# First loads reordered, and the turning of x moved from between the chunks into their middle

**Profile.** How to read it: one execution, slowest core, us unless ns; L and a number is a source line. 1 busy time by engine, 2 the same in 40 slices (tenths; PEclk the granted TensorE clock), 3 DMA queues, 4 the chain that set the end, 5 groups by cost and what they waited for, 6 DMA issues and landing times.

```text
span 1658.5 us, 31494 instructions
## 1 busy us (share of the span) xinstructions
PE 1642.0 (99%) x12435; PEld 1603.5 (97%) x12435; DVE 987.3 (60%) x1382; ACT 705.5 (43%) x1071; POOL 128.8 (8%) x225
## 2 busy tenths in 40 slices
PE   8999999999999999999999999999999999999998
PEld 8999999978799999999999999999999999999998
DVE  4477767566498986666884444444444444444553
ACT  4344444456653333344553434344333433333443
POOL 1122232421201100000000000000000000000000
PEclk9999999999999999999999999999999999999999
DMA  6699999687478876678558788788988787557562
GB/s 209 200 328 309 339 329 354 209 272 238 161 239 275 286 261 214 225 244 267 162 166 265 245 269 253 252 289 311 316 299 265 248 266 253 190 165 248 191 200 99
DMA packets 205832, 410.97 MB, mean 248 GB/s; under 512 B 12412, under 2 KB 108534, under 8 KB 201488
## 3 DMA queue, kind: packets, MB, share of 16 engines
q1 hardware_dynamic: 178480, 254.08, 46.9%
q10 hardware_dynamic: 8160, 91.66, 16.5%
q0 software_dynamic: 19104, 64.00, 11.4%
HBM read 403.50 MB, written 94.92 MB: 301 GB/s over the span
## 4 chain that ended last, share of the span: by engine, by line
PE 95%; DMA 3%; DVE 1%; ACT 1%; issue 0%; ACTq 0%; DVEq 0%
PE bank L1680 93%; DMA raw<-in_w_ffn_out_dram 2%; PE bank L1683 2%; DMA xs_s<-in_x_sample_dram 1%; DVE wlo L1126 1%; ACT whi L705 0%; DVE GBL L1658 0%; DVE SP L1247 0%; ACT KTB L884 0%; ACT PT L813 0%; DVE SP L1227 0%; ACT KTA L884 0%; DVE SP L1260 0%; DVE SUMS L1464 0%; DVE SP L1225 0%
## 5 line engine op out<-in xcount | busy, mean ns | idle before, releaser
L1126 DVE TENSOR_TENSOR wlo<-raw,whi 128x1024 fp32r<-128x1024 f32 x473 | 576.7, 1223 | 559.8 <-ACT whi L705 558.2
L705 ACT ACTIVATE whi<-raw 128x1024 fp32r<-128x1024 f32 x473 | 500.2, 1060 | 782.9 <-PE bank L1680 603.5
L1680 PE MATMUL bank<-X1H,whi 128*128 128x288 f32 x1280 | 378.9, 296 | 0.0
L1680 PE MATMUL bank<-XH,whi 128*128 128x288 f32 x1248 | 377.7, 303 | 0.0
L1680 PE MATMUL bank<-X1L,whi 128*128 128x288 f32 x1280 | 377.6, 295 | 0.0
L1680 PE MATMUL bank<-X1H,wlo 128*128 128x288 f32 x1280 | 376.3, 294 | 0.0
L1680 PE MATMUL bank<-XL,whi 128*128 128x288 f32 x1248 | 368.1, 295 | 0.0
L1680 PE MATMUL bank<-XH,wlo 128*128 128x288 f32 x1248 | 366.8, 294 | 0.0
L1680 PEld LDWEIGHTS bank<-XH,whi 128*128 128x128 f32 x1248 | 234.1, 188 | 13.5 <-issue 12.0
L1680 PEld LDWEIGHTS bank<-X1H,wlo 128*128 128x128 f32 x1280 | 241.1, 188 | 0.0
L1680 PEld LDWEIGHTS bank<-X1L,whi 128*128 128x128 f32 x1280 | 240.2, 188 | 0.0
(11 more groups left out here) (319 smaller groups left out, 1722.5 us busy)
## 6 DMA issues: line engine op xcount, KB each, us to landing
raw<-in_w_ffn_in_dram SPq DMA_DIRECT2D x176, 512.0 KB, 3.8
raw<-in_w_in_dram SPq DMA_DIRECT2D x156, 512.0 KB, 5.9
out_dram<-in_cache_b_dram ACTq DMA_DIRECT2D x28, 2336.0 KB, 11.1
raw<-in_w_ffn_out_dram SPq DMA_DIRECT2D x88, 512.0 KB, 4.9
KST<-in_cache_b_dram POOLq DMA_DIRECT2D x32, 512.0 KB, 5.7
QST<-tok_scratch POOLq DMA_DIRECT2D x32, 512.0 KB, 7.8
VST<-in_cache_b_dram POOLq DMA_DIRECT2D x16, 1024.0 KB, 7.3
raw<-in_w_out_dram SPq DMA_DIRECT2D x32, 512.0 KB, 5.0
```

The costliest lines, as they stand in the source:

```text
L705: nc.scalar.activation(whi[s][:, :], raw[s][:, :], ACT.Copy).then_inc(hi_done, 1)
L1126: nc.vector.tensor_tensor(wlo[s][:, :], raw[s][:, :], whi[s][:, :].bitcast(F32), ALU.subtract).then_inc(lo_done, 1)
L1680: return nc.tensor.matmul(out, lhsT, rhs, start=start, stop=stop, **kw)
```

**Old kernel.**

| what | value |
|---|---|
| time, median of three runs | 1660.98 us |
| profiled execution: time | 1660.3 us |
| profiled execution: span | 1658.5 us |
| TensorE busy | 1642.0 us (99%) |
| VectorE busy | 987.3 us (60%) |
| ScalarE busy | 705.5 us (43%) |
| chain that ended last, share of matrix products' line (L1680) | 93% |
| the same chain, share of the load of the new tokens' rows | 1% |
| unit matrix, 64 KB: issue to landing | 3.2 us |
| granted TensorE clock, 0 to 8, 8 to 12, 12 to 16 us | 0.96, 0.50, 0.73 |
| the same, in each stretch from 16 to 60 us | 1.00 |

**Task.**

```python
D_MODEL, SEQ, DEC_BATCH, DEC_SEQ = 2048, 256, 8, 4

def in_proj(x, w):                       # x: (b, s, 2048), w: (2048, 9984)
    b, s = x.shape[:2]
    h = jnp.einsum('bsd,de->bse', x, w)
    qa, ka, va, qb, kb, vb, ga, gb = jnp.split(h, SPLIT_POINTS, axis=-1)
    ...

qa, ka, va, qb, kb, vb, ga, gb = in_proj(xp, w_in[l])      # prompt
...
qa, ka, va, qb, kb, vb, ga, gb = in_proj(xs, w_in[l])      # new tokens
```

**Change tried.** Sync's queue now brings the unit matrix and the first of the four pieces of new tokens' rows ahead of the first piece of x; the other three pieces go out ahead of chunks 2, 3 and 4. ScalarE's queue loads none of them any more. TensorE turns only tiles 0 and 1 ahead of chunk 0; tiles 2k+2 and 2k+3 are turned in chunk k, after its second output tile, for k = 0 to 6. Three instead of four products of the ones run ahead of chunk 0. ScalarE's and VectorE's orders of work are as before.

```diff
-IDLE = (11, 4)
+IDLE = (11, 3)
...
+            def new_piece(j):
+
+                sp.dma_start(xs_s[:, j, :], bass.AP(x_sample.tensor, 512 * j, [[P, 4], [D, NS], [1, P]])).then_inc(xs_in[j], 16)
+
+            sp.dma_start(ident[:, :], ident_in).then_inc(id_in, 16)
+            new_piece(0)
             x_piece(0)
...
                             for q in ((), (1,), (2,), (3,), (4, 5, 6, 7), (), (), ())[k]:
                                 x_piece(q)
+                            if k in (2, 3, 4):
+                                new_piece(k - 1)
...
-            act.dma_start(ident[:, :], ident_in).then_inc(id_in, 16)
-            for j in range(4):
-                act.dma_start(xs_s[:, j, :], bass.AP(x_sample.tensor, 512 * j, [[P, 4], [D, NS], [1, P]])).then_inc(xs_in[j], 16)
...
                 for k in range(8):
                     if known_below(g, 1):
-                        for t in range(0 if k == 0 else 2 * k + 2, min(2 * k + 4, KT)):
-                            x_turn(t)
                         if k == 0:
+                            x_turn(0)
+                            x_turn(1)
                             idle(IDLE[1])
                         pe.wait_ge(xl_done, 2 * k + 2 if k else 1)
-                    chunk_products(ph, i, k, 2 * k, XH, XL, 0, k == 0, k == 7, free_wait(ph, i))
+                    def next_turns(m, k=k):
+                        if m == 1 and k < 7:
+                            x_turn(2 * k + 2)
+                            x_turn(2 * k + 3)
+
+                    chunk_products(ph, i, k, 2 * k, XH, XL, 0, k == 0, k == 7, free_wait(ph, i),
+                                   between=next_turns if known_below(g, 1) else None)
```

**Forecast.** TensorE, busy 1642.0 of 1658.5 us, was taken as the bound, so delays to its first products move the end. 1661.0 - 4.3 (earlier start) + 10 (seven late chunks) = 1667 us, range 1662 to 1672; slower 0.75.

**Outcome.** Run time stayed within half a per cent, up by 0.47%.

The changed kernel takes 1667.77 us, median of five runs (1665.22 to 1668.3), against 1658.93 us before (1658.11 to 1661.17, also five). (Three of these five are the runs of which the median was 1660.98 us.) The ratio is 1.0047, 95% interval 1.0036 to 1.0058: slower by 8.8 us. The profiled execution took 1667.82 us, its span is 1666.0 us.

The account below looks back on a forecast made before the run.

Parts of the forecast that it names:

- the sum: Whole kernel: 1661.0 us before, minus 4.3 us gained at the start, plus about 10 us lost in stalls, giving 1667 us.
- The period of a chunk: Chunk with a mid-chunk turn: next chunk starts 1.6 + 3.3 + 0.1 = 5.0 us after it, 1.4 us late.
- Seven stalls of 1.4 us: Seven chunks have a late turn ahead of them: about 10 us lost, slightly more where new tokens' rows are copied.
- The gain of the earlier loads: Kernel start: first turn's inputs there at about 6 us, first product at about 9.5 instead of 13.84, 4.3 us gained.
- Nothing is given back later: Chunks after the late ones: they have no slack to give back the about 10 us lost.
- The fall of the granted clock: TensorE's new gaps: the granted clock falling there could make the time worse than forecast; no size given.
- The way to the other side: Weights' splits stay ahead of the copies, so only the earlier start counts: 1656.7 us; chance of faster 0.08.

**Why the prediction was right.**

The forecast was 1667 us (1662 to 1672), slower; measured were 1667.77 us, 8.8 us above the 1658.93 of before. The direction and the mechanism were right. That the time itself was met within 0.8 us is partly luck: the sum (1661.0 - 4.3 + 10) began at 1661.0 us, 2.1 us above the 1658.93 of five runs, and so forecast a loss of about 6 us where 8.8 were measured.

**Main cause: the weights queue behind late copies.** ScalarE and VectorE each run one fixed order, in which the split of a chunk's weights (into the high and the low part) stands behind the copies of that chunk's two x tiles. The change moved the turns of these tiles from ahead of the chunk before to its middle and left this order. So the weights, though landed, wait for the turn: in the changed kernel TensorE waited 9.5 us in all for low parts of weights ahead of the chunks 1 to 7, and 7.9 us of these, ahead of the chunks 2 to 7, for splits that began straight after the copies. With loads and turns of the changed kernel but, from chunk 2 on, the weights split ahead of the copies, the kernel took 1658.91 us instead of 1667.77, which is 1.0005 (0.9996 to 1.0014) of the 1658.0 us of before in the same set of runs. With the turns moved and the loads left as they were, it took 1670.4 us, 1.008 (1.0065 to 1.0095) of before. The page "PSUM — Partial Sum Buffer" of the Trainium skill (section "Engine vs sequencer instructions") says that the queues of these two engines are strictly first in, first out. The trace agrees: in the changed kernel ScalarE's split of chunk 3 begins at 23.39, after copies that began at 22.85 and for which it had waited 3.49 us, and no row has a split overtake copies.

**The period of a chunk was right.** The prediction took 1.6 us to mid-chunk, 3.3 us from turn to low part as the profile before had it, and 0.1 us up to the next chunk's first product: 5.0 us, where a chunk took 3.62 before. The changed kernel shows 5.09 us, and 5.38 where rows of new tokens are copied too. Turning 0.8 us earlier gave 4.29 and 4.58 us.

**The number of stalls was right, their sum a little low.** Seven stalls of 1.4 us, about 10 us, were forecast. From first product to the start of chunk 7 the kernel before took 39.34 - 13.84 = 25.50 us, the changed one 46.81 - 9.77 = 37.04: 11.5 us more. The excess lies in the chunks in which new rows are turned (5.38 us where 5.0 was forecast), in chunk 0, and in chunk 6, which had no turn ahead of chunk 7 before (3.27 us then, 5.10 now). One of the seven has a cause that the forecast left out: ahead of chunk 1 TensorE waited 1.61 us, and there the weights landed 0.27 us after the copies had ended, so in that execution the loads would have held that chunk as late with any order.

**The gain of the earlier loads was mis-sized.** Forecast were 4.3 us, from a first turn at about 6 us instead of 10.32 and the same 3.5 us behind it. Between the two profiled executions it was 4.07 us (first product at 13.84, then 9.77), but by another way: the turn started 5 us earlier, not 4.3, and then the first weights, landed at 8.27, held the split back by 1.55 us. And it is no steady gain. With the loads changed alone the kernel took 1657.43 us against 1658.0 us, ratio 1.0 (0.9991 to 1.0009). The forecast read the start from one execution, whose first turn came at 10.32 us; with the same loads and only the turns moved, another execution turned at 8.30 us. The execution that was read was also a long one: it took 1660.3 us, where 26 of 27 later runs of the same kernel took less and the median was 1658.0, and its granted clock was at half speed (0.50) from 8 to 12 us. So part of the 4.3 us was probably the price of that one start; how large a part is not shown. How much an early first product is worth in the median is not settled; with the loads changed alone it came at 9.49 us, but the rows show new waits, 1.35 us for a piece of x ahead of chunk 0 and 1.03 us ahead of chunk 1. On top of late turns the new loads are worth more: 1670.4 us without them, 1667.77 us with them, 2.6 us less in a separate set of runs.

**Nothing is given back later, as was said.** From the start of chunk 7 to the end it is 1619.2 us in the profiled executions before and after.

**The fall of the granted clock did not come.** The prediction feared it in the new gaps, with a still longer time. The profiled execution of the changed kernel shows 1.00 from its start through all its gaps of 1.2 to 1.6 us.

**The way to the other side failed at its condition.** This rival, 1656.7 us, wanted the splits of the weights ahead of the copies; the code has them behind. Made so, the kernel took 1658.91 us, not the 1656.7 named for it: that figure, 4.3 us below before, rested on the mis-sized gain of the loads.

**What to carry to other kernels.**

To move a producer later, look at what stands behind its consumer in that engine's order, not only at who needs its result: here x was ready in time, and weights that had nothing to do with it were late. Either the queue's order moves with the producer or the producer stays as far ahead as the whole chain behind it is long (3.3 us here, against 1.9 us left by a turn in mid-chunk). And a start read from one execution is one sample: here the consumer of the same first loads began at 10.32 us in one execution and at 8.30 us in another.

**What the runs showed of the hardware that was not expected.**

How long TensorE stands idle did not by itself tell whether its granted clock falls. In the changed kernel it waited 3.03 us ahead of the first product and kept full speed (2.4 GHz); with the turns a quarter of a chunk earlier it waited 3.43 us there and kept it too. In the kernel with the turns moved and the loads as before it waited only 2.17 us, up to 8.30 us, and then worked for 1.4 us at full speed; as that work ended, the clock fell to half speed (1.2 GHz). The next wait, 1.43 us, came at half speed already, and more than 5 us of work behind it ran at half speed as well. Windows of the changed kernel (from:to, length, busy us of TensorE and its weight loads, of VectorE, ScalarE, GpSimd, then granted clock, DMA share, GB/s):

```profile
8.00:9.00 1.00, 0.00 (x0) 0.00 (x0) 0.07 (x1) 0.73 (x2) 0.00 (x0) 1.00 0.99 339
9.00:10.00 1.00, 0.23 (x2) 0.26 (x3) 1.00 (x2) 0.42 (x1) 0.00 (x0) 1.00 0.98 262
```

The same windows of the kernel with the turns moved and the loads as before, later ones too:

```profile
8.00:9.00 1.00, 0.70 (x7) 0.73 (x8) 0.00 (x0) 0.15 (x1) 0.00 (x0) 1.00 1.12 365
9.00:10.00 1.00, 0.70 (x7) 0.51 (x5) 0.56 (x3) 1.00 (x4) 0.00 (x0) 0.83 1.08 291
10.00:11.00 1.00, 0.00 (x0) 0.00 (x0) 1.00 (x4) 0.71 (x2) 0.00 (x0) 0.50 1.07 342
...
14.00:16.00 2.00, 2.00 (x11) 1.98 (x11) 0.77 (x2) 1.14 (x3) 0.00 (x0) 0.50 1.11 340
16.00:18.00 2.00, 1.44 (x10) 1.24 (x9) 1.31 (x2) 0.57 (x1) 0.00 (x0) 0.88 0.91 299
```

The 0.83 of 9 to 10 us is a mean: a third of that microsecond at 0.50, the rest, in which TensorE worked, at 1.00. At 0.50 chunk 0 lasted 6.85 us, against 5.62 us in the changed kernel (9.77 to 15.39). One execution of each is too little to say what decides the clock.
